# Value products in row pairs, with the first half of the scores ahead of the straight ones in steps 8 to 23

## The edit

The product of the masked probabilities with a tile of 128 keys is made of two products of 64 keys each, one on the upper and one on the lower 64 rows of TensorE, each over only those queries that its keys reach. `row_pairs` gives for each half the pairs (key tile, first output column, first column of the probabilities, columns), side 0 for keys 0 to 63 and side 1 for keys 64 to 127. In the straight products side 0 serves head 0 and side 1 head 1; in the crossed ones it is the other way round. The crossed ones wait for the semaphore of the straight ones. In steps 0 to 7 a half of the scores stands between straight and crossed; in steps 8 to 23 the order is first half of the scores, straight products of both halves of the unit before, second half of the scores, crossed products of both halves. The keys' projection in the steps that begin a sequence is cut into two even parts. The late weight loads are cut into four DMAs each, one in a unit, from step 9 to step 22.

```diff
--- before.py
+++ after.py
@@ -59,7 +59,7 @@
         return ((0, 320), (320, 320))
     if not begins(S):
         return ((128, 512),)
-    return ((0, 512), (512, 128)) if S == 0 else ((64, 448), (512, 128))
+    return ((0, 320), (320, 320)) if S == 0 else ((64, 288), (352, 288))
 
 
 def stage(S, half):
@@ -70,6 +70,22 @@
     if half == 0:
         return ((4, 384, 128, 0), (0, 0, 128, 128), (1, 0, 256, 256))
     return ((2, 128, 256, 0), (3, 256, 256, 256))
+
+
+def row_pairs(S, half):
+
+
+
+    if group_of(S) == 2:
+        r = 32 * half
+        if half == 0:
+            return (((1, 128, 0, 192), (0, 0, 192, 192)), ((0, 0, 192, 128), (1, 256, 64, 128)),
+                    ((2, 384, 384, 64), (2, 416, 448, 64)))
+        return ((4, 128 + r, 0, 192), (3, r, 192, 192)), ((3, r, 192, 128), (4, 256 + r, 64, 128))
+    if half == 0:
+        return (((4, 384, 0, 128), (0, 0, 128, 128)), ((0, 0, 128, 64), (4, 448, 64, 64)),
+                ((1, 0, 256, 192), (1, 64, 320, 192)))
+    return ((2, 128, 0, 192), (2, 192, 64, 192)), ((3, 256, 256, 192), (3, 320, 320, 192))
 
 
 def columns_of(S, half):
@@ -273,6 +289,7 @@
         self.mark(("mk", u, half), "mk")
 
     def values(self, u, half):
+        self.mark(("pa", u, half), "pa")
         self.mark(("pv", u, half), "pv")
         if half:
             self.mark(("od", u), "od")
@@ -497,10 +514,9 @@
     conv_at = {(g, n): (("cvD" if g == 0 else "cvP"), n + 1 + (6 if g == 2 else 0)) for g in range(3) for n in range(6)}
     CONV = {(1 + n, 1): (1, n) for n in range(6)}
     CONV.update({(8 + n, 1): (2, n) for n in range(6)})
-    LOADW = {(8, 2): "AG", (12, 1): "GA1", (13, 1): "GB0", (14, 1): "BG", (15, 1): "GA0", (16, 1): "GB1",
-             (17, 1): "PAB0", (18, 1): "PAB1"}
-    lw_need = {n: 16 for n in LAST_W}
-    lw_need["PAB0"] = lw_need["PAB1"] = 32
+    LOADW = {(9 + i, 2): ("AG", i) for i in range(4)}
+    LOADW.update({(13 + n // 3, 1 + n % 3): (("GA1", "GB0", "BG", "GA0", "GB1", "PAB0", "PAB1")[n // 4], n % 4) for n in range(28)})
+    lw_need = {n: 64 for n in LAST_W}
     sq_at = {t: n + 1 for n, (_, t) in enumerate(SQUARES)}
     batch_of = {S: b for b, S in STEP_OF.items()}
     rso_at = [16 * ((b in STEP_OF) + (b == 0) + (2 if b < 10 else 1)) for b in range(len(BATCH))]
@@ -956,30 +972,41 @@
                         ins = PE.matmul(out, lhsT=k[:, kc:kc + 128], rhs=q[:, q0:q0 + m], start=True, stop=True)
             filled(ins, ("s", u, half))
 
-        def values(u, half):
+        def products(u, half, swap):
+
             S, p = u // 4, u % 4
+            for i, pair in enumerate(row_pairs(S, half)):
+                for side, (t, out0, col, n) in enumerate(pair):
+                    j, rows = side ^ swap, slice(64 * side, 64 * side + 64)
+                    out, pm = od[:, j, :], pmb[half][rows, j, col:col + n]
+                    if group_of(S) < 2:
+                        out = out[:, out0:out0 + n]
+                    else:
+                        out = bass.AP(out.tensor, out.offset + out0, [list(out.ap[0]), [64, n // 32], [1, 32]])
+                        pm = pm.rearrange("p (c q) -> p c q", q=32)
+                    ins = PE.matmul(out, lhsT=va[rows, vslot(S, t), p, 64 * j:64 * j + 128],
+                                    rhs=pm, start=(half == swap == i == 0), stop=False, skip_group_check=True)
+            return ins
+
+        def straight(u, half):
+
+            S = u // 4
             pe.wait_ge(*K.at["mk", u, half])
             if half == 0:
                 if u:
                     pe.wait_ge(*K.at["od", u - 1])
                 pe.wait_ge("ones", 12)
-            k = half
-            for i, (t, q0, m, col) in enumerate(stage(S, half)):
+            elif S < LEAD:
+                pe.wait_ge(*K.at["pv", u, 0])
+            for t, _, _, _ in stage(S, half):
                 if not (t == 0 and group_of(S) < 2 and not begins(S)):
                     pe.wait_ge(*K.at["e", "v", S, t])
-                for j in range(2):
-                    out, pm = od[:, j, :], pmb[k][:, j, col:col + m]
-                    if q0 is None:
-                        out = bass.AP(out.tensor, out.offset + 384, [list(out.ap[0]), [32, 2], [64, 2], [1, 32]])
-                        pm = pm.rearrange("p (r c q) -> p r c q", r=2, c=2)
-                    elif group_of(S) == 2:
-                        out = out.rearrange("p (c r q) -> p c r q", c=8, r=2)[:, q0 % 256 // 32:q0 % 256 // 32 + 6, half, :]
-                        pm = pm.rearrange("p (c q) -> p c q", c=6)
-                    else:
-                        out = out[:, q0:q0 + m]
-                    ins = PE.matmul(out, lhsT=va[:, vslot(S, t), p, 64 * j:64 * j + 128],
-                                    rhs=pm, start=(half == 0 and i == 0), stop=False, skip_group_check=True)
-            filled(ins, ("pv", u, half))
+            products(u, half, 0).then_inc(sem("pa"), 1)
+
+        def crossed(u, half):
+
+            pe.wait_ge(*K.at["pa", u, half if u // 4 < LEAD else 1])
+            filled(products(u, half, 1), ("pv", u, half))
 
         def reciprocals(p):
 
@@ -1037,25 +1064,32 @@
                 u = 4 * S + p
                 if S < LEAD:
                     if u:
-                        values(u - 1, 1)
+                        straight(u - 1, 1)
                     scores(u, 0)
+                    if u:
+                        crossed(u - 1, 1)
                     for key in first_groups(S + 1, p):
                         project(key)
-                    values(u, 0)
+                    straight(u, 0)
                     scores(u, 1)
+                    crossed(u, 0)
                     for key in second_groups(S + 1, p):
                         project(key)
                 else:
                     scores(u, 0)
+                    if u > 4 * LEAD:
+                        straight(u - 1, 0)
+                    straight(u - 1, 1)
                     scores(u, 1)
                     if u > 4 * LEAD:
-                        values(u - 1, 0)
-                    if u:
-                        values(u - 1, 1)
+                        crossed(u - 1, 0)
+                    crossed(u - 1, 1)
                     for key in first_groups(S + 1, p) + second_groups(S + 1, p):
                         project(key)
         for half in range(2):
-            values(4 * NSTEP - 1, half)
+            straight(4 * NSTEP - 1, half)
+        for half in range(2):
+            crossed(4 * NSTEP - 1, half)
         for key in AHEAD[7:]:
             project(key)
         for p in range(4):
@@ -1618,19 +1652,18 @@
             pool.wait_ge("tail", 2)
             POOL.tensor_copy(out=tail[64:128, :, 64:128], in_=masks[64:128, 16:24, 64:128]).then_inc(sem("tail"), 1)
 
-        def load_last(name):
+        def load_last(name, piece):
+
+            lo, rows = 2 * piece, slice(256 * piece, 256 * piece + 256)
             if name.startswith("PAB"):
-                half = int(name[3])
-                for br in range(2):
-                    src = (wpa_d, wpb_d)[br].ap()[:, 512 * half:512 * half + 512].rearrange("(kc p) c -> p kc c", p=128)
-                    POOL.dma_start(out=lw[name][:, 4 * br:4 * br + 4, :], in_=src).then_inc(sem(("lw", name)), 16)
-                return
-            if name.startswith("WO"):
-                src = wout_d.ap()[:, 512 * int(name[2]):512 * int(name[2]) + 512]
+                w, rows, cols = (wpa_d, wpb_d)[piece // 2], slice(256 * (piece % 2), 256 * (piece % 2) + 256), 512 * int(name[3])
+            elif name.startswith("WO"):
+                w, cols = wout_d, 512 * int(name[2])
             else:
-                col = {"AG": COL_AGATE, "BG": COL_BGP, "GA0": COL_G, "GA1": COL_G + 512, "GB0": COL_G + 1024, "GB1": COL_G + 1536}[name]
-                src = win_d.ap()[:, col:col + 512]
-            POOL.dma_start(out=lw[name][:, :, :], in_=src.rearrange("(kc p) c -> p kc c", p=128)).then_inc(sem(("lw", name)), 16)
+                w = win_d
+                cols = {"AG": COL_AGATE, "BG": COL_BGP, "GA0": COL_G, "GA1": COL_G + 512, "GB0": COL_G + 1024, "GB1": COL_G + 1536}[name]
+            POOL.dma_start(out=lw[name][:, lo:lo + 2, :],
+                           in_=w.ap()[rows, cols:cols + 512].rearrange("(kc p) c -> p kc c", p=128)).then_inc(sem(("lw", name)), 16)
 
         def merge(c, oc):
             m = 8 * c + oc
@@ -1669,8 +1702,10 @@
                 if (S, p) in CONV:
                     convert(*CONV[S, p])
                 if (S, p) in LOADW:
-                    name = LOADW[S, p]
-                    if name == "AG":
+                    name, piece = LOADW[S, p]
+                    if piece:
+                        pass
+                    elif name == "AG":
                         pool.wait_ge(*K.at["u", 7, 4])
                     elif name in ("GA1", "GB0"):
                         pool.wait_ge("sq", len(SQUARES))
@@ -1678,16 +1713,15 @@
                         pool.wait_ge(("rso", 11), rso_at[11])
```

(11 more changed lines are left out.)

## What the kernel has to compute

```python
def _dilated_attention(q, k, v, rel_bias):   # (B, S, G, H, Dh)
    # groups (window, dilation) = (128,1), (512,4), (2048,16); offs = (-64..64) * dilation
    s = jnp.einsum('bqhd,bqkhd->bhqk', qb[:, :, g], kg) + bias   # scale 1/8, masked outside
    lse = jax.nn.logsumexp(s, axis=-1)
    p = jnp.exp(s - lse[..., None])
    outs.append(jnp.einsum('bhqk,bqkhd->bqhd', p, vg))
    ...
    out = jnp.sum(softmax(lses over groups) * outs)

def reference(...):
    h = _rmsnorm(x, norm_gain[l])
    z = h @ w_in[l]
    a_in, a_gate, q, k, v, b_gp, g_logits = jnp.split(z, splits, axis=-1)
    y_a = (_multiscale_pool(a_in, ...) * silu(a_gate)) @ w_proj_a[l]
    y_b = (_dilated_attention(q, k, v, rel_bias) * silu(b_gp)) @ w_proj_b[l]
    gates = sigmoid(g_logits + b_gate)
    x = x + (gates[0] * y_a + gates[1] * y_b) @ w_out[l]
    return _rmsnorm(x, final_gain)
```

## Baseline

| | |
|---|---|
| median of 3 runs | 1478.94 us (1478.48 to 1479.33) |
| the profiled execution | 1469.35 us, span 1468.3 us |
| TensorE busy | 1363.2 us (93%), mean granted clock 0.978 |
| VectorE, ScalarE, GpSimd busy | 54%, 41%, 21% |
| value products, line 980 | 960 instructions, 104.0 us busy |
| scores, line 956 | 896 instructions, 64.3 us busy |
| stores of `od` | 192, median 3.7 us from issue to landing |
| chain that ended last | TensorE 71%, DMA 13%, VectorE 7% |

### Profiler output for the unedited kernel

One profiled execution on the slowest core, in us unless ns is written; L12 is line 12 of the kernel. 1 busy time (PEld: TensorE's weight loads), 2 busy tenths in 40 slices (PEclk: granted clock), 3 DMA queues, 4 the chain that ended last, 5 costly groups with the idle time before them and its releaser, 6 DMA issues.

```text
span 1468.3 us, 23802 instructions; the slowest of 8 cores (1451.1 to 1468.3 us)
## 1 busy us (share of the span) xinstructions
PE 1363.2 (93%) x7880; PEld 671.2 (46%) x7880; DVE 789.8 (54%) x1184; ACT 595.8 (41%) x825; POOL 302.4 (21%) x236
## 2 busy tenths in 40 slices
PE   0869999999998999999999998979999999999998
PEld 0324444444554555455555554434444444444443
DVE  1434555454454555455456577765656555665545
ACT  2225555554452333333333342234444444444444
POOL 0100111111022132100000004344232424242411
PEclk9969999999999999999999999999999999999999
DMA  9934866865577757877844448756564555563542
GB/s 222 197 86 103 195 176 177 198 177 121 116 160 129 167 125 131 146 136 124 172 113 85 108 95 191 160 156 172 171 187 135 156 166 168 157 193 108 144 144 101
DMA packets 162646, 219.01 MB, mean 149 GB/s; under 512 B 50990, under 2 KB 99639, under 8 KB 161376
## 3 DMA queue, kind: packets, MB, share of 16 engines
q1 hardware_dynamic: 121312, 141.73, 35.2%
q0 software_dynamic: 28896, 41.68, 18.9%
q10 hardware_dynamic: 12320, 34.08, 7.3%
HBM read 208.19 MB, written 50.94 MB: 176 GB/s over the span
## 4 chain that ended last, share of the span: by engine, by line
PE 71%; DMA 13%; DVE 7%; issue 3%; SPq 3%; ACT 1%; POOL 0%; DVEq 0%; ACTq 0%; POOLq 0%
PE p_pj L841 11%; PE p_pj L849 8%; PE p_st L1001 6%; PE p_od L980 5%; PE p_pj L860 4%; DMA o_scr<-s_odb 4%; PE p_st L841 4%; PE p_pj L857 4%; PE p_st L1023 3%; PE p_st L956 3%; PE p_st L1012 3%; PE p_pj L1001 3%; PE p_od L1001 2%; DMA s_xres<-x 2%; PE p_st L925 2%
## 5 line engine op out<-in xcount | busy, mean ns | idle before, releaser
L1153 ACT ACTIVATE s_psb<-p_st 128x1024 bf16<-128x1024 f32 x192 | 182.7, 985 | 278.7 <-PE p_st L956 168.5
L841 PE MATMUL p_pj<-s_ws,s_xnb 128*128 128x512 bf16 x720 | 170.4, 383 | 0.0
L849 PE MATMUL p_pj<-s_xnb,s_ws 128*128 128x320 bf16 (+3 forms) x1008 | 166.2, 315 | 0.0
L1650 POOL TENSOR_TENSOR s_o<-s_o,s_o 128x512 f32<-128x512 f32 x60 | 96.2, 1604 | 208.3 <-DMA s_o<-o_scr 203.7
L1403 DVE TENSOR_TENSOR s_pmb<-s_psb,s_masks 128x1024 bf16<-128x1024 bf16 x128 | 89.2, 697 | 89.6 <-ACT s_psb L1153 64.5
L1640 POOL TENSOR_TENSOR s_merged<-s_mg 128x512 bf16<-128x512 f32 x64 | 87.9, 1374 | 232.1 <-DVE s_mg L1455 232.1
L1412 DVE COPY s_odb<-p_od 128x1024 f32<-128x1024 f32 x96 | 117.0, 1219 | 24.9 <-DMA o_scr<-s_odb 20.9
L1608 POOL TENSOR_SCALAR s_ws<-s_stg,s_gain 128x512 bf16<-128x512 f32 x48 | 75.5, 1583 | 254.7 <-DMA s_stg<-w_in 254.7
L849 PEld LDWEIGHTS p_pj<-s_xnb,s_ws 128*128 128x128 bf16 x1008 | 92.3, 98 | 71.0 <-issue 0.6
L980 PE MATMUL p_od<-s_pmb,s_va 128*128 128x256 bf16 (+2 forms) x960 | 104.0, 250 | 9.0 <-DVE s_pmb L1403 5.0
L1309 DVE TENSOR_TENSOR s_kb<-p_pj,s_rb 128x320 bf16<-128x320 f32 (+3 forms) x126 | 65.2, 528 | 76.6 <-PE p_pj L849 76.4
(11 more groups left out here) (201 smaller groups left out, 2041.1 us busy)
## 6 DMA issues: line engine op xcount, KB each, us to landing
o_scr<-s_odb SPq DMA_DIRECT2D x192, 128.0 KB, 3.7
s_o<-o_scr SPq DMA_DIRECT2D x90, 256.0 KB, 5.4
s_rowb<-x ACTq DMA_DIRECT2D x39, 512.0 KB, 10.6
s_xt<-x_nat SPq DMA_DIRECT2D x32, 512.0 KB, 6.0
s_xnb<-x_res POOLq DMA_DIRECT2D x12, 1280.0 KB, 11.7
s_xres<-x SPq DMA_DIRECT2D x28, 512.0 KB, 5.2
out<-s_xres SPq DMA_DIRECT2D x28, 512.0 KB, 3.1
s_stg<-w_in ACTq DMA_DIRECT2D x12, 1024.0 KB, 12.3
```

The source lines that it names most:

```text
L841: ins = PE.matmul(out, lhsT=xtokens(S, t, dc), rhs=w[:, 2, dc, :] if kind == "v" else wai[:, dc, :], start=(dc == 0), stop=(dc == 7))
L849: ins = PE.matmul(out[:, 0:n], lhsT=w[:, 0, dc, 128 * p:128 * p + 128], rhs=x[:, dc, c0:c0 + n], start=(dc == 0), stop=(dc == 7))
L1153: ACT.activation(out=psb[n % 2][:, :, 0:m], in_=st_of(u, half)[:, :, 0:m], func=AF.Exp, scale=0.125).then_inc(sem("exp"), 1)
L1650: POOL.tensor_tensor(out=tiles[0][:, :].rearrange("p (m r) -> p m r", r=r), in0=tiles[0][:, :].rearrange("p (m r) -> p m r", r=r), in1=til ...
```

## A guess before measuring

TensorE was taken to bound the attention steps; 26 us of shorter bursts, against 9 us of waits and 3 us of weight loads, with some 4 us from late loads, netted 18 us less: 1461 us, range 1449 to 1473.

## On the chip

Run time went down by 1.3%.

| | before | after |
|---|---|---|
| median, slowest core | 1479.13 us (1478.48 to 1480.0) | 1461.53 us (1454.19 to 1462.18) |
| ratio | | 0.9869, 95% interval 0.9837 to 0.9901 |
| profiled execution | 1469.35 us | 1461.14 us |
| span, mean of its 8 cores | 1459.3 us | 1443.2 us |

A forecast was written before the change was run, and what follows sets the result against it.

The forecast's parts named there:

- the gain in the bursts: Attention value products: 13 us in steps 0 to 7, 8 in 8 to 15, 5 in 16 to 23, together 26 us.
- That TensorE sets the pace, so that a shorter burst shortens the kernel: Attention steps: TensorE runs burst into burst with few waits, so shorter bursts shorten the kernel almost one for one.
- One surcharge of 0.12 us around a 64-row burst: Attention bursts: about 0.12 us is paid around each 64-row burst, counted once per half in steps 0 to 7.
- The wait between the straight and the crossed products, 0.07 us on 128 bursts: Attention: crossed bursts wait until straight ones land and can't load weights before; 0.07 us each, 9 us lost.
- The rival of 0.3 us on each, a full drain: Between straight and crossed, TensorE drains fully: about 0.3 us on 128 bursts, 38 us, leaving 1487 us; slower had chance 0.05.
- 3 us for pairs of 64 columns bound by weight loads: Attention value products: pairs of 64 columns are bound by their weight loads, costing 3 us.
- Evening out the key projection, "worth nothing": Keys' projection: cutting it into even parts was claimed to gain nothing.
- The loads in quarters, 4 us: Late weight loads: cut in quarters, some 4 us back from TensorE's 9.9 us key waits and a 15.9 us store.

## Looking back

### Why the prediction was right on the time and wrong on its parts

The forecast was 18 us less and 17.6 were measured. That the total fits is luck: the gain in the bursts was put four times too high, and waits that the sum hardly had made up for it.

**The main cause.** The masked corners that the value products no longer compute. With the row pairs alone the ratio was 0.9897 against 0.9869 for the whole change, 12.8 of 16.2 us by the mean core; and the same pairs over all columns, with everything else of the change kept, gave 0.9955 and 8.9 ± 1.7 us more. The new key parts and weight loads add 3.4 ± 1.8 us together. How the dropped corners turn into time is less clear than that they do, as the parts below show.

**That TensorE sets the pace, so that a shorter burst shortens the kernel: half right.** The dropped columns take 18.8 us from TensorE. In the profiled executions 15.6 us of that show in the attention, over all executions 8.9 ± 1.7 us reach the time. Moving the straight products (the first set of a unit's 64-row products, the crossed ones being the second) ahead of all scores took a further 8.9 us from TensorE's bursts in steps 8 to 23, and those steps got 1.4 us shorter in the profiled execution, while TensorE's waits for VectorE's results grew by 4.7 us; the mean core of all executions gained 4.4 ± 4.2 us.

**One surcharge of 0.12 us around a 64-row burst: the step that failed.** The surcharge has two sides. Going from 128-row to 64-row work stretches the burst ahead by 0.09 us (the projection's eight products 1.73 us before, 1.82 after), and coming back stretches the last one by about 0.12. In steps 0 to 7 the kernel before paid the entry inside the 0.53 us of its products, whose columns are 0.43 us, and the prediction counted that whole excess as gain. With 0.77 + 0.09 = 0.86 us the half costs what it did. The forecast was 0.21 less per half before the waits, 13 us; the stretch got 2.4 us shorter. The Trainium skill, "TensorEngine Tiling (Array Packing)", section Key Properties, says that "Changing tiling mode (not just tile) drains the TensorE". These traces fit that, with 0.09 us going in.

**The wait between the straight and the crossed products, 0.07 us on 128 bursts: right in kind, too small.** The crossed products start 0.15 us after the straight ones end, however many columns there are. It costs 0.11 us a unit in steps 8 to 15 and 0.17 in 16 to 23, measured by hiding it, and about 0.10 per half in steps 0 to 7 (the scores between the two take 0.32 us for 512 pair columns, which are 0.21). That is 64 x 0.105 + 32 x 0.112 + 32 x 0.166 = 15.6 us, not 9, and it is why the units of steps 16 to 23, with 0.16 us of columns dropped, went from 1.27 to 1.27 us. The rival of 0.3 us on each, a full drain, is not there. Without the wait two row groups could add into one bank at once; that wasn't tried.

**3 us for pairs of 64 columns bound by weight loads: not there in steps 0 to 7.** The straight half with a 64-column pair takes 0.178 us, the one with two pairs of 192 takes 0.176, both for 384 columns.

**Together** the bursts give 3.4 us by rows: nothing in steps 0 to 7, 32 x 0.11 in 8 to 15, nothing in 16 to 23. The forecast for them was 26 - 12 = 14. The pairs alone measured 12.8 ± 1.2, so most of what they bring isn't in the length of the bursts. In the profiled execution of the pairs alone, 9.8 us shorter than the one of the kernel before, 3.9 us are fewer waits of TensorE (91.5 and 95.4), 2.4 us a higher granted clock while it works (19.2 and 21.6 lost), and 3.5 us shorter work, which is what the bursts give.

**The start is no gain of the pairs on TensorE.** It is shorter in all six kernels with row pairs (first copy at 105.1 to 109.6 us against 110.8 to 112.4 in the three without), by one wait: the first products with the masks wait for their DMA and begin at 72.9 to 76.5 us in the six and at 78.3 to 80.0 in the three (core means). No value product has run by then, and from there to the first copy all nine take 32.1 to 33.1 us. Why the transfer lands earlier stays open. It is 2.7 us of the 16.1 between the two profiled executions.

**Evening out the key projection, "worth nothing": wrong.** It takes away 12 waits, 5.8 to 12.7 us by core, in which the queries waited for VectorE's copy of the long first part: with parts of 448 and 128 columns TensorE had only eight products of 128 columns to cover that copy, with two of 288 it has eight of 288. Alone on the kernel before it gained nothing that can be measured (ratio 1.0014), and the waits for keys and for stores together stayed at 17.7 us. That the whole weight loads kept them there is argued, not shown. With the loads cut it counts: putting the old parts back into the changed kernel made steps 8 to 15 8.2 us longer in the profiled execution, though the mean core over all executions lost only 2.8 ± 2.4. The prediction had the row with the 12 waits, and put it down to the loads.

**The loads in quarters, 4 us: the net is about right, the way isn't.** Alone they take 8.1 us off steps 8 to 15 and put 6.8 us onto 16 to 23. The Trainium skill, "DMA: Bandwidth & Descriptors", section Issuing engines are not separate DMA queues, has the transfers started by ScalarE, SyncE and GpSimd interleave on the same 16 engines; the stretches fit that: what the loads stop disturbing in one place they seem to disturb in another. By time their gain, undoing them in the changed kernel, is 3.6 ± 1.9 us.

**What stays open.** The pairs over all columns, with the new key parts and loads, were 7.3 ± 1.1 us faster than the kernel before, though their bursts take 15.6 us more by rows. In the profiled execution TensorE's waits are 20.9 us shorter (74.5 and 95.4) and 5.1 us less are lost to the clock (16.5 and 21.6). No run shows why longer bursts go with so much shorter waits, and the pairs over all columns weren't run without the key parts and loads. The profiled executions give the keys and loads 9.2 us up to the 96th copy (872.9 and 863.7), the mean core over all executions 3.4 ± 1.8. One execution of each kernel is too few for stretches with such waits, and the split of the 17.6 us between them and the pairs is known to some 5 us only. The total has its own doubt: the four times of the kernel before that stand beside the result are 1478.5 to 1480.0 us, while 37 later ones have a median of 1476.8 (1459.7 to 1487.9). The mean core gives 16.2 ± 1.6 us.

### What to carry to other kernels

A sum over bursts must go from the start of the burst ahead to the start of the burst behind, as a change of row mode is paid by the neighbours. By the rows of this case, products of 64 rows shorten a burst where they drop columns, not by running in pairs, and here 0.44 us of scores hid a wait between two sets of them where 0.21 didn't. Bursts are not the whole time: here the waits around them moved more than they did. A repeated wait with a fixed count (12 here) names a place in the code; find what stands before it, and test the small repairs together as well as alone, since one can hide another's gain.

### What the runs showed of the hardware

A wait can cost more than its length. Just ahead of and in the first stretch of each fence below TensorE waits twice for 2 us and more, and its granted clock there is half, before the change in the second stretch too (core 2, columns: stretch, its length, busy time of PE, PEld, DVE, ACT and POOL, granted clock, DMA share, GB/s; the first fence is before, the second after):

```profile
95.20:102.00 6.80, 3.76 (x20) 1.98 (x21) 5.23 (x8) 0.00 (x0) 0.00 (x0) 0.51 0.09 36
102.00:105.50 3.50, 3.50 (x10) 1.21 (x8) 0.00 (x0) 0.69 (x1) 0.00 (x0) 0.50 0.00 0
105.50:110.00 4.50, 4.50 (x22) 2.02 (x21) 0.00 (x0) 1.37 (x2) 0.00 (x0) 0.99 0.00 0
```

```profile
95.20:102.00 6.80, 4.53 (x19) 1.86 (x18) 3.58 (x6) 0.00 (x0) 0.00 (x0) 0.51 0.00 0
102.00:105.50 3.50, 3.50 (x18) 1.57 (x17) 0.00 (x0) 1.37 (x2) 0.00 (x0) 1.00 0.00 0
```

Before, TensorE is at 1.2 GHz until 105.5 us and has 10 products between 102 and 105.5; after, it is at 2.4 GHz from 102 and has 18. The same shows behind a wait of 2.8 us in step 21 of the changed kernel, core 2, where the next products of a unit take 0.79 and 0.77 us in place of 0.47 and 0.48:

```profile
803.83 2.39 PE L873 MATMUL p_pj<-s_xnb,s_ws 128*128 128x512 bf16 x8 [2.80 <-DVE s_kb L1343]
...
806.55 0.79 PE L987 MATMUL p_od<-s_pmb,s_va 64*128 64x192 bf16 x10
807.14 0.53 PE L972 MATMUL p_st<-s_qb,s_kb 64*128 64x192 bf16 x4
807.50 0.77 PE L987 MATMUL p_od<-s_pmb,s_va 64*128 64x192 bf16 x10
```

Shorter waits left the clock alone: on core 5 of the kernel before, with its twelve waits for keys of 0.43 to 0.64 us, it is granted in full (1.00) from 105 to 600 us.

Pairs of 64-row products into two banks run at one column a cycle even when they are short: 384 columns in 0.176 to 0.178 us, of which 0.16 are columns at 2.4 GHz.
